# A hybrid attention and state-space layer on eight cores: c's row read once and spread by PE, small inputs moved behind weight panels

## The chip, the cores and the metric

The kernel runs on all 8 cores of one Trainium2 chip, as one program that each core executes on its own 64 tokens, without any exchange between cores. A core has five engines that run their own instruction streams: TensorE (PE) for matrix products, VectorE (DVE), ScalarE (ACT) and GpSimd (POOL) for element work, and SyncE (SP), which issues most of the transfers from device memory. The engines meet only in semaphores. The metric is the device time of the slowest core in microseconds; smaller is better.

## What is computed

One layer of a backbone over 512 latent tokens and 256 context tokens of width 1024. Cut to what matters here:

```
mod = silu(c) @ w_mod + b_mod                    # 1024 -> 6 x 1024, one row for all latent tokens
sh1, sc1, g1, sh2, sc2, g2 = split(mod)
h = rmsnorm(x) * (1 + sc1) + sh1                 # context tokens: the same with c_ctx
cq, ckv, kr, u, gates = split(h @ w_in)
a = attention(q from cq, k and v from ckv, kr; rotary tables)    # latent tokens see all tokens
s = glu(state_space(u; B, C, lambda))            # both directions over the tokens
x = x + g1 * ((sigmoid(ga) * a + sigmoid(gs) * s) @ w_out)
h2 = rmsnorm(x) * (1 + sc2) + sh2
x = x + g2 * (silu(conv3(h2 @ w_up).gate) * conv3(h2 @ w_up).value) @ w_down
```

All of it is float32. Each core computes keys, values and state inputs for all 768 tokens, and everything else for its own 64 tokens and their two neighbours (66 rows).

## The kernel before, in words

All weights come as panels of 128 partitions x 2048 numbers (1 MB), in the order of one list, `STREAM`: six mod1, ckv, kr, two mod1, two mod2, two u, fourteen mod2, two cq, ukv, two uq, eight gate, and then the late ones (wo, glu, wout, up, down). SP issues them in that order with `load(n)`, into a ring of buffers; `load(n)` first waits until the buffer's earlier panel is used up. Buffers 4 and 5 of the ring hold the two u panels for long, so mod2 turns in four buffers. One queue carries everything that SP issues, in the order in which it is issued.

The product `silu(c) @ w_mod` is made in two ways. The first third (shift and scale ahead of attention, panels mod1) is made by PE, with `cs`, the columns silu(c) and silu(c_ctx). The other two thirds (panels mod2) are made by DVE: each half panel holds 128 rows of w_mod's transpose, and `mod_panel` (L1190) multiplies it with `c_row`, silu(c) laid out in full on each of the 128 partitions, and sums along the row. So DVE needs `c_row` on all partitions. Before, SP reads c with a broadcast to 128 partitions (L504), and ACT applies silu to the whole tile (L782).

The order of the work on each engine is written out by hand. On PE: the first two mod1 products, the transposes of x, the other mod1 products, the latent products (L1643), the u tiles, cq, ukv, uq, gates, the transposes of keys (L1714), attention, state space, output, feed-forward. On DVE: constants, the scaling of x, the scaling of the transposed x by `gain1`, the 16 mod2 panels, one of four tables `BP`, the values, the key scaling that ends in `ksb`, and so on. On POOL: powers of lambda, the input matrix `BB` from `Bld`, the table `BP` of group 0, the table `E`, further tables, and the scaling of the queries in between (`qsb`, which needs DVE's `qst`).

Eleven small inputs are read as well. `Bld` and `CT` are the matrices B and C of the state space; `qkg` are two norm gains for queries and keys; `rope_own` and `rope` are rotary tables; `order`, `shift`, `seen`, `perm` and `row_mask` say how a core orders tokens and chunks. Before, SP issues all of them in one block between mod2's second panel and u's first one. Two semaphores count them, `consts_in` and `attn_in`.

## Time and profile before

| | us |
|---|---|
| median of 3 runs | 446.43 |
| lowest and highest of them | 445.07, 460.64 |
| profiled execution, its own time | 446.88 |
| its span on the slowest core (first to last instruction) | 445.0 |
| spans of the 8 cores | 441.0 to 445.0 |
| PE busy in the span | 365.3 |
| DVE busy | 295.5 |
| POOL busy | 221.1 |
| ACT busy | 163.5 |

The span is the time between the first and the last instruction of a core; the device time lies 1.9 us above it. A core moves 97.34 MB. Busy time of an engine says how much it had to do, not whether the end hangs on it: for that, the chain of waits is followed back from the last instruction.

### The profile page before, as it was taken

What the parts mean: (1) busy time and instruction counts of PE and PEld (TensorE: products, weight loads), DVE (VectorE), ACT (ScalarE), POOL (GpSimd) and SP (SyncE); (2) the same over time, 40 slices, a digit from 0 to 9 for tenths busy, and PEclk for the clock granted to TensorE, in tenths of its full rate; (3) what the DMA queues carried; (4) which work ended last, traced back from release to release, by engine and by line L of the source; (5) the groups of instructions that cost most, each with busy time, mean ns of one, the idle gap of its engine ahead of it and who ended that gap; (6) DMA issues with size and microseconds to landing.
All of it is one profiled execution on the core that took longest, in us unless ns stands there. A gap on an engine that the chain in (4) does not pass through costs nothing.

```text
span 445.0 us, 6765 instructions; the slowest of 8 cores (441.0 to 445.0 us)
## 1 busy us (share of the span) xinstructions
PE 365.3 (82%) x2487; PEld 241.4 (54%) x2487; DVE 295.5 (66%) x644; ACT 163.5 (37%) x365; POOL 221.1 (50%) x258
## 2 busy tenths in 40 slices
PE   0138799999991599969887849879997999999995
PEld 0017577544450245547467737735365878888731
DVE  6740276999899999951674999995326466666511
ACT  2466310511020133113565934312223656666320
POOL 1193099999999998999999990101000000000000
PEclk9999889999996599969999988989999999999999
DMA  8999969889994007520400251699999999999600
GB/s 207 300 355 281 346 219 340 323 282 303 286 302 157 1 0 267 205 96 0 143 2 1 60 147 33 152 264 338 340 342 344 348 345 338 323 345 339 249 1 24
DMA packets 22979, 97.34 MB, mean 219 GB/s; under 512 B 3584, under 2 KB 9568, under 8 KB 12962
## 3 DMA queue, kind: packets, MB, share of 16 engines
q1 hardware_dynamic: 22002, 95.20, 65.5%
q10 hardware_dynamic: 944, 1.70, 1.0%
q8 instruction: 20, 0.33, 0.3%
q14 instruction: 13, 0.11, 0.1%
HBM read 94.57 MB, written 2.33 MB: 218 GB/s over the span
## 4 chain that ended last, share of the span: by engine, by line
PE 40%; DVE 10%; issue 4%; ACT 2%; DVEq 0%; ACTq 0%
PE ps L1549 25%; PE ps L1935 4%; DVE W L1429 2%; PE ps L1725 2%; PE ps L1775 2%; PE ps L1916 2%; DVE W L1084 2%; PE ps L1714 2%; DVE SBD L1084 1%; DVE tmpB L1084 1%; DVE tmpA L1084 1%; PE ps L1861 1%; PE ps L1734 1%; PE ps L1834 1%; DVE ring_lo L480 1%
## 5 line engine op out<-in xcount | busy, mean ns | idle before, releaser
L1190 DVE SCALAR_TENSOR_TENSOR ring<-ring,c_row 128x1024 f32<-128x1024 f32 x32 | 51.3, 1624 | 10.1 <-DMA ring<-in_panels 9.5
L1092 DVE SCALAR_TENSOR_TENSOR cv<-ps,VEC,cv 128x64 f32<-128x64 f32 x88 | 23.0, 282 | 30.8 <-ACT cv L1055 29.3
L1549 PE MATMUL ps<-ring,h2T 128*67 128x256 f32 x176 | 41.7, 379 | 0.3 <-DVE ring_lo L480 0.3
L1549 PE MATMUL ps<-ring,xnT 128*128 128x512 f32 x96 | 41.5, 592 | 0.0
L1549 PE MATMUL ps<-ring,ckv 128*128 128x512 f32 x48 | 23.7, 652 | 14.9 <-DVE V L1088 14.6
L1549 PE MATMUL ps<-ring,hoT 128*66 128x256 f32 (+1 forms) x160 | 35.4, 380 | 0.0
L1591 PE MATMUL ps<-ring,cs 128*32 128x256 f32 x128 | 10.3, 447 | 26.8 <-DMA ring<-in_panels 26.0
L1549 PE MATMUL ps<-up_hi,h2T_hi 128*67 128x256 f32 x88 | 28.6, 325 | 2.9 <-DVE ring_lo L480 2.9
L1549 PEld LDWEIGHTS ps<-ring,xnT 128*128 128x128 f32 x96 | 18.2, 190 | 22.1 <-issue 22.0
L1549 PEld LDWEIGHTS ps<-ring,hoT 128*66 128x66 f32 x160 | 22.7, 143 | 12.1 <-issue 2.3
L1549 PEld LDWEIGHTS ps<-ring,h2T 128*67 128x67 f32 x176 | 22.8, 139 | 10.6 <-ACT Usb L1046 0.4
L1643 PE MATMUL ps<-kvw,xnT 128*128 128x288 f32 x96 | 26.2, 439 | 1.6 <-DVE xnT L1089 1.6
L480 DVE TENSOR_TENSOR ring_lo<-ring,up_hi 128x1024 fp32r<-128x1024 f32 x22 | 26.7, 1219 | 0.0
L1549 PEld LDWEIGHTS ps<-ring,ckv 128*128 128x128 f32 x48 | 9.8, 210 | 27.6 <-DVE V L1088 15.7
L1549 PE MATMUL ps<-ring_lo,h2T_hi 128*67 128x256 f32 x88 | 24.6, 279 | 0.0
L634 POOL TENSOR_TENSOR pt<-E,zp 128x512 f32<-128x512 f32 (+5 forms) x28 | 24.6, 877 | 0.0
L1549 PE MATMUL ps<-up_hi,h2T_lo 128*67 128x256 f32 x88 | 24.6, 279 | 0.0
L1643 PEld LDWEIGHTS ps<-kvw,xnT 128*128 128x128 f32 x96 | 19.8, 208 | 7.5 <-issue 1.6
L634 POOL TENSOR_TENSOR E<-E,zp 128x512 f32<-128x512 f32 (+5 forms) x28 | 22.8, 813 | 2.2
L761 POOL TENSOR_TENSOR gdiag<-ident,modb 128x1024 f32<-128x1024 f32 x2 | 3.8, 1902 | 39.3 <-PE ps L1861 25.1
L474 ACT ACTIVATE up_hi<-ring 128x1024 fp32r<-128x1024 f32 x22 | 23.1, 1052 | 0.0
L1046 ACT ACTIVATE Usb<-ps,row_scale 67x256 f32<-67x256 f32 x22 | 10.4, 471 | 34.3 <-PE ps L1549 34.3
(272 smaller groups left out, 868.6 us busy)
## 6 DMA issues: line engine op xcount, KB each, us to landing
ring<-in_panels SPq DMA_DIRECT2D x78, 1024.0 KB, 18.5
xall<-in_x SPq DMA_DIRECT2D x1, 2048.0 KB, 15.7
TTm<-kf_scratch SPq DMA_DIRECT2D x32, 64.0 KB, 3.3
u_scratch<-ust ACTq DMA_DIRECT2D x6, 256.0 KB, 7.1
ring<-in_panels SPq DMA_DIRECT2D x2, 768.0 KB, 11.0
ustage<-u_scratch SPq DMA_DIRECT2D x8, 192.0 KB, 3.9
ring<-in_panels SPq DMA_DIRECT2D x2, 576.0 KB, 9.8
xall<-in_ctx SPq DMA_DIRECT2D x1, 1024.0 KB, 20.4
```

Source lines behind the costliest of these rows:

```text
L474: act.activation(up_hi[f % 4][:, :], ring[SLOT[n]][:, PW // 2:], ACT.Copy).then_inc(up_hi_ready, 1)
L480: dve.tensor_tensor(ring_lo[SLOT[n]][:, PW // 2:], ring[SLOT[n]][:, PW // 2:], up_hi[f % 4][:, :].bitcast(F32), ALU.subtract).then_inc(up_ ...
L634: ch(pool.tensor_tensor(o_, x_.to_broadcast(shape), y_.to_broadcast(shape), ALU.mult))
L1046: act.activation(Usb[f % 3][:, :], own_bank("up", f)[0:ROWS + 1, 0:256], ACT.Identity, scale=row_scale[:, 0:1]).then_inc(up_read, 1)
L1084: return V_.tensor_tensor(o_, x_, y_, op)
L1092: return V_.scalar_tensor_tensor(out=o_, in0=x_, scalar=s, in1=y_, op0=op0, op1=op1)
L1190: ins = V_.scalar_tensor_tensor(out=w[:, i, :] if last else vjunk[:, :], in0=w[:, i, :], scalar=1.0, in1=c_[:, :], op0=ALU.mult, op1=ALU.m ...
L1429: ch(V_.tensor_tensor_scan(w, decays, w, 0.0, ALU.mult, ALU.add))
L1549: ins = pe.matmul(out_, w_, x_, start=(first and i == 0), stop=(last and i == len(wx) - 1))
L1591: ins = pe.matmul(bank[6 + p % 2][g:g + 32, 0:256], cs[:, k, :], w[:, k, :], start=k < 4, stop=k >= 4)
L1643: ins = pe.matmul(bank[t][:, 0:KVL + ROPE], xnT[:, k, P * t:P * t + P], kvw[:, k, :], start=k == 0, stop=k == KD - 1)
L1935: ins = pe.matmul(bank[4][OWN * half:OWN * half + OWN, :], actT[:, k, :], w[:, kk, 512 * half:512 * half + 512], start=k == 0, stop=k == K ...
```

## The change

The row of c is read once, into partition 0 (4 KB). ACT applies silu to that one row. PE spreads it: a product of a column of ones with one row gives that row on all 128 partitions, 512 columns at a time, so two products fill two banks of PSUM, and ACT copies them to `c_row`. PE waits for that copy ahead of the transposes of x, which use the same banks.

The block of small inputs is taken apart. `Bld` goes ahead of mod2's first panel, `CT` ahead of mod2's fifth, `qkg`, `rope_own` and `rope` ahead of cq's first, the other five ahead of gate's first. The rotary tables are now counted by `attn_in` (four transfers), the rest by `consts_in` (five), and DVE's two waits stand as one wait behind the scaling of the queries.

```diff
--- before.py
+++ after.py
@@ -390,7 +390,7 @@
             "consts_ready cs_ready sumsq1 sty_ready xs_ready xs_A xT_mm xT_A xT_D xoT_mm xoT_ready")
         mod1_pe, mrow_ready, mod1_T, gain1_ready, gain2_ready, mod2_used = sems(
             "mod1_pe mrow_ready mod1_T gain1_ready gain2_ready mod2_used")
-        c_in, c_row_ready = sems("c_in c_row_ready")
+        c_in, c_spread, c_row_ready = sems("c_in c_spread c_row_ready")
         h_A, h_D, hoT_ready, msel_ready, cs_zero = sems("h_A h_D hoT_ready msel_ready cs_zero")
         lat_read, sq_lat, lat_T, ckv_read, kr_ready = sems("lat_read sq_lat lat_T ckv_read kr_ready")
         cq_sq, cq_read, cqn_ready, cq_T, cqT_ready, uq_sq, uq_read, qst_ready, q_ready = sems(
@@ -501,24 +501,27 @@
                 sp.dma_start(ring[SLOT[n]][:, 0:w], a["panels"][n][:, 0:w]).then_inc(raw_in[SLOT[n]], 16)
 
             sp.dma_start(VEC[:, :], a["vectors"]).then_inc(vec_in, 16)
-            sp.dma_start(c_row[:, :], a["c"].rearrange("(o n) -> o n", o=1).to_broadcast([P, D])).then_inc(c_in, 16)
+            sp.dma_start(c_row[0:1, :], a["c"].rearrange("(o n) -> o n", o=1)).then_inc(c_in, 16)
             load(0)
             sp.dma_start(xall[:, CT_N:, :], a["x"].rearrange("(t p) n -> p t n", p=P)).then_inc(x_in, 16)
             sp.dma_start(xall[:, 0:CT_N, :], a["ctx"].rearrange("(t p) n -> p t n", p=P)).then_inc(ctx_in, 16)
             sp.dma_start(x1[:, :], a["x_own"]).then_inc(own_in, 16)
             for n in range(1, N_LATE):
-                if n == N_OF["u"][0]:
+                if n == N_OF["mod2"][0]:
                     sp.dma_start(Bld[:, :, :, :], a["b"]).then_inc(b_in, 16)
+                if n == N_OF["mod2"][4]:
                     sp.dma_start(CT[:, :, :, :, :], a["c_states"]).then_inc(cst_in, 16)
-                    sp.dma_start(order[:, :, :], a["order"]).then_inc(consts_in, 16)
+                if n == N_OF["cq"][0]:
                     for r, name in enumerate(("q_norm_g", "k_norm_g")):
                         sp.dma_start(qkg[:, r, :], a[name].rearrange("(o n) -> o n", o=1).to_broadcast([P, QK])).then_inc(attn_in, 16)
+                    sp.dma_start(rope_own[:, :], a["rope_own"]).then_inc(attn_in, 16)
+                    sp.dma_start(rope[:, :, :], a["rope"].rearrange("(t p) n -> p t n", p=P)).then_inc(attn_in, 16)
+                if n == N_OF["gate"][0]:
+                    sp.dma_start(order[:, :, :], a["order"]).then_inc(consts_in, 16)
                     sp.dma_start(shift[:, :], a["shift"].rearrange("(o n) -> o n", o=1).to_broadcast([P, 3])).then_inc(consts_in, 16)
                     sp.dma_start(seen[:, :], a["seen"]).then_inc(consts_in, 16)
                     sp.dma_start(perm[:, :], a["perm"]).then_inc(consts_in, 16)
                     sp.dma_start(row_mask[:, :], a["row_mask"]).then_inc(consts_in, 16)
-                    sp.dma_start(rope_own[:, :], a["rope_own"]).then_inc(consts_in, 16)
-                    sp.dma_start(rope[:, :, :], a["rope"].rearrange("(t p) n -> p t n", p=P)).then_inc(consts_in, 16)
                 load(n)
             sp.wait_ge(k_T, 2 * H)
             for i in range(3):
@@ -727,8 +730,7 @@
             shq, shr = [ROWS, H, QK], [ROWS, H, ROPE // 2]
             r1, r2 = qsb[:, :, NOPE:NOPE + 16], qsb[:, :, NOPE + 16:]
             co, si = rope_own[:, None, 0:16].to_broadcast(shr), rope_own[:, None, 16:].to_broadcast(shr)
-            pool.wait_ge(attn_in, 32)
-            pool.wait_ge(consts_in, 16 * 7)
+            pool.wait_ge(attn_in, 64)
             pool.wait_ge(uq_read, 2)
             pool.wait_ge(qst_ready, 1)
             ch.step(tt(qsb[:, :, :], qsb[:, :, :], qst[:, 0, :, None].to_broadcast(shq), ALU.mult))
@@ -779,9 +781,11 @@
                            ACT.Silu).then_inc(cs_ready, 1)
 
             act.wait_ge(c_in, 16)
-            act.activation(c_row[:, :], c_row[:, :], ACT.Silu).then_inc(c_row_ready, 1)
+            act.activation(c_row[0:1, :], c_row[0:1, :], ACT.Silu).then_inc(cs_ready, 1)
             act.wait_ge(sin_arg, 1)
             act.activation(TMP[:, 10:12, :], TMP[:, 8:10, :], ACT.Sin).then_inc(sin_done, 1)
+            act.wait_ge(c_spread, 1)
+            act.activation(c_row[:, :], ps[:, 0:2, :].rearrange("p a n -> p (a n)"), ACT.Copy).then_inc(c_row_ready, 1)
 
             def mod1_row(p):
                 act.wait_ge(mod1_pe, p + 1)
@@ -925,7 +929,7 @@
                     exp(i + 1)
                 if i == 5:
                     act.wait_ge(utok_in, 16 * L)
-                    act.wait_ge(consts_in, 16 * 7)
+                    act.wait_ge(consts_in, 16 * 5)
                     group_order(0, (1,))
 
             def diagonal_blocks(b):
@@ -1257,8 +1261,6 @@
             ts(cqs[:, :], cqs[:, :], own_st[:, 4:5]).then_inc(cqn_ready, 1)
 
 
-            V_.wait_ge(attn_in, 32)
-            V_.wait_ge(consts_in, 16 * 7)
 
             def cp1_part(i):
 
@@ -1303,6 +1305,7 @@
             rsqrt(qst[:, 0, :], own_st[:, 8:16], qst[:, 1, :], last=qst_ready)
 
 
+            V_.wait_ge(attn_in, 64)
             kg = qkg[:, 1, :]
             ks, rk = stq[:, 0], stq[:, 1]
             shk, shn, shr = [P, NT, H], [P, NT, H, NOPE], [P, NT, H, ROPE]
@@ -1598,10 +1601,14 @@
                 ins.then_inc(mod1_T, 1)
 
 
-            pe.wait_ge(cs_ready, 1)
+            pe.wait_ge(consts_ready, 1)
+            pe.wait_ge(cs_ready, 2)
+            for half in range(2):
+                ins = pe.matmul(bank[half][:, :], ones[0:1, :], c_row[0:1, 512 * half:512 * half + 512], start=True, stop=True)
+            ins.then_inc(c_spread, 1)
             for p in range(2):
                 mod1_products(p)
-            pe.wait_ge(consts_ready, 1)
+            pe.wait_ge(c_row_ready, 1)
             pe.wait_ge(xs_ready, TT_N)
             for k in range(KD):
                 if k >= 3:
@@ -1835,7 +1842,7 @@
                                                 Win_[b][:, r, d, m, 64 * g2:64 * g2 + 64], u_[:, 2 * m + g2, :], start=True, stop=True)
                 ins.then_inc(v_mm, 1)
 
-            pe.wait_ge(consts_in, 16 * 7)
+            pe.wait_ge(consts_in, 16 * 5)
             turn_u(0, 0)
             turn_bp(0)
             turn_u(0, 1)
```

On SP's queue, in the stretch from mod1's last two panels to gate's first, the small inputs stand in one block before and in four places now. Names with `ring` are weight panels, the number is the buffer's.

```order
 L501 DMA ring_49<-in_panels 128x2048 [waits mod1_pe]
 L501 DMA ring_50<-in_panels 128x2048 [waits mod1_pe]
+L511 DMA Bld<-in_b 128x512
 L501 DMA ring_51<-in_panels 128x2048 [waits mod1_pe]
 L501 DMA ring_52<-in_panels 128x2048 [waits mod1_pe]
-L511 DMA Bld<-in_b 128x512
-L512 DMA CT<-in_c_states 128x1024
-L513 DMA order<-in_order 96x192
...
-L519 DMA row_mask<-in_row_mask 67x1
-L520 DMA rope_own<-in_rope_own 66x32
-L521 DMA rope<-in_rope 128x4x32
 L501 DMA ring_53<-in_panels 128x2048 [waits mod1_pe]
```

The eleven inputs stood between mod2's second panel (`ring_52`) and u's first (`ring_53`); now nothing stands there, and `Bld` stands two panels earlier.

On ACT, at the start of the program, the rows before are these, from silu of c's row to the first square of x (`junk`).

```order
L782 ACTIVATE c_row<-c_row 128x1024 [waits c_in]
L784 ACTIVATE TMP<-TMP 128x64 [waits sin_arg]
L788 ACTIVATE mrow<-ps 128x256 [waits mod1_pe]
L796 ACTIVATE junk,stv<-xall 128x1024 [waits x_in,consts_ready]
```

And now these.

```order
L784 ACTIVATE c_row<-c_row 1x1024 [waits c_in]
L786 ACTIVATE TMP<-TMP 128x64 [waits sin_arg]
L788 ACTIVATE c_row<-ps 128x1024 [waits c_spread]
L792 ACTIVATE mrow<-ps 128x256 [waits mod1_pe]
L800 ACTIVATE junk,stv<-xall 128x1024 [waits x_in,consts_ready]
```

The silu works on one partition, and a copy out of PSUM stands between the sine and the first copy of a mod1 product.

On PE, the program now starts with these rows; the first two are new, and the wait for `c_row_ready` ahead of the transposes is.

```order
L1607 MATMUL ps<-c_row,ones 128x512 [waits cs_ready,consts_ready]
L1607 MATMUL ps<-c_row,ones 128x512
L1594 MATMUL ps<-ring_49,cs 32x256 [waits raw_in0]
L1594 MATMUL ps<-ring_49,cs 32x256 x7
L1594 MATMUL ps<-ring_50,cs 32x256 [waits raw_in1]
L1594 MATMUL ps<-ring_50,cs 32x256 x7
L1617 MATMUL ps<-ident,xall 128x128 [waits xs_ready,c_row_ready]
```

The two spreading products stand ahead of the first mod1 product, and nothing else on PE is moved.

## Rows read from the trace of the kernel before

**Rows 1.** The chain of waits up to 200 us: start us, us, what.

```profile
193.72 2.66 PE ps L1714 x12
```

**Rows 2.** Waits, 0 to 210 us: who <- for whom: us in total, times, longest.

```profile
PE ps L1549 <- DVE V L1088: 15.2, 1, 15.2
...
DVE ring L1190 <- DMA ring<-in_panels: 11.3, 5, 8.8
...
PE ps L1714 <- DVE ksb L1084: 3.3, 1, 3.3
...
POOL qsb L561 <- DVE qst L1092: 2.2, 1, 2.2
```

**Rows 3.** DVE in order of time, mod2's stretch: start us, us, instruction [idle before].

```profile
58.38 1.64 DVE L1190 SCALAR_TENSOR_TENSOR ring<-ring,c_row 128x1024 f32<-128x1024 f32 x1
...
73.49 1.67 DVE L1190 SCALAR_TENSOR_TENSOR ring<-ring,c_row 128x1024 f32<-128x1024 f32 x1 [8.80 <-DMA ring<-in_panels]
...
123.12 0.92 DVE L1084 TENSOR_TENSOR modb<-modb,VEC 128x32 f32<-128x32 f32 x1
```

**Rows 4.** SP's transfers in order of time: start of issue us, us to issue.

```profile
13.65 19.09 SPq L501 DMA_DIRECT2D ring<-in_panels  x1
...
42.45 0.44 SPq L511 DMA_DIRECT2D Bld<-in_b  x1
...
47.87 5.69 SPq L519 DMA_DIRECT2D row_mask<-in_row_mask  x1
...
59.39 0.97 SPq L501 DMA_DIRECT2D ring<-in_panels  x2
```

**Rows 5.** All engines in order of time, the start and PE's products.

```profile
8.34 1.06 ACT L782 ACTIVATE c_row<-c_row 128x1024 f32<-128x1024 f32 x1 [4.70 <-DMA c_row<-in_c]
...
16.81 1.06 ACT L796 ACTIVATE junk<-xall 128x1024 f32<-128x1024 f32 x1 [3.48 <-DMA xall<-in_x]
...
49.03 1.07 PE L1591 MATMUL ps<-ring,cs 128*32 128x256 f32 x16 [1.52 <-DMA ring<-in_panels]
...
78.95 7.03 PE L1549 MATMUL ps<-ring,xnT 128*128 128x512 f32 x16
...
123.08 2.79 PE L1549 MATMUL ps<-ring,hoT 128*66 128x192 f32 x16 [1.45 <-DMA ring<-in_panels]
```

(A float32 product stands as two records, so x16 are eight products.)

**Rows 6.** Stretches: us, busy of the engines, PE's clock, DMA share, GB/s.

```profile
3.00:7.00 4.00, 0.00 (x0) 0.00 (x0) 3.05 (x17) 0.44 (x2) 0.00 (x0) 1.00 0.96 144
8.00:11.00 3.00, 0.04 (x4) 0.07 (x7) 2.56 (x15) 1.20 (x2) 0.00 (x0) 1.00 0.94 366
...
54.00:62.00 8.00, 8.00 (x27) 6.00 (x28) 7.93 (x13) 3.75 (x7) 6.62 (x6) 0.79 0.31 87
...
88.00:94.00 6.00, 6.00 (x15) 2.66 (x14) 5.97 (x7) 1.35 (x4) 5.70 (x7) 1.00 0.65 210
94.00:120.00 26.00, 26.00 (x62) 11.59 (x61) 22.83 (x44) 2.39 (x4) 24.59 (x28) 1.00 1.01 333
```

**Rows 7.** Groups of DVE, 73.4 to 91 us, then 93 to 108 us.

```profile
L1190 DVE SCALAR_TENSOR_TENSOR ring<-ring,c_row 128x1024 f32<-128x1024 f32 x9 | 18.4, 2071 | 8.9 <-DMA ring<-in_panels 8.8
...
L1190 DVE SCALAR_TENSOR_TENSOR ring<-ring,c_row 128x1024 f32<-128x1024 f32 x11 | 13.5, 1257 | 0.2
```

**Rows 8.** POOL in order of time, from `Bld` to the end of the first table.

```profile
55.30 0.78 POOL L561 TENSOR_TENSOR BB<-Bld,TMP 128x256 f32<-128x256 f32 x1 [12.20 <-DMA Bld<-in_b]
...
69.40 1.10 POOL L634 TENSOR_TENSOR BP<-BB,LP 128x512 f32<-128x512 f32 x1
...
88.81 2.13 POOL L661 TENSOR_TENSOR BP<-BP,pt 128x512 f32<-128x512 f32 x1
```

**Rows 9.** Stretches behind mod2, columns as in the other stretches.

```profile
154.00:156.00 2.00, 2.00 (x4) 0.84 (x3) 2.00 (x5) 0.66 (x2) 1.92 (x2) 0.50 0.00 0
168.00:190.00 22.00, 22.00 (x99) 13.06 (x97) 20.39 (x48) 5.27 (x13) 18.81 (x27) 1.00 0.58 210
124.00:193.60 69.60, 49.40 (x179) 26.52 (x177) 67.27 (x103) 14.07 (x40) 64.77 (x57) 0.90 0.44 151
```

## The prediction

> **What bounds the kernel now.** I read the chain of waits first. Its oldest piece is a PE instruction, the transpose of the keys (L1714) at 193.72 us [rows 1]; all that comes later runs from there. The view of the waits says for whom that instruction waited: 3.3 us for DVE's `ksb` [rows 2]. So the question for the first 194 us is what DVE was doing. Followed backwards, DVE is busy 67.3 of the 69.6 us from 124 us to `ksb` [rows 9]: key and query scaling, the value copies (PE waits 15.2 us for the first of them [rows 2]), the second table of `BP`. Ahead of that stand the 16 mod2 panels, 32 halves of L1190, from 58.38 to 123.12 us [rows 3], and in them is DVE's one large hole: five waits for panels, 11.3 us in all, 8.8 of it one wait that ends at 73.49 us [rows 2, 3]. Ahead of 58.38 the clock is set by the transfers: the last mod1 panel is waited for and lands at 49.03 us [rows 5], and everything up to mod2 hangs on it.
>
> The reader is to see three facts. First, the hole is not lack of bandwidth: from 54 to 62 us the 16 DMA engines are busy 31% of the time at 87 GB/s, against 333 GB/s at 94 to 120 us [rows 6]. Second, the reason is the SP queue: from 42.45 us it issues eleven small inputs; `row_mask` alone holds it from 47.87 us for 5.69, `rope_own` and `rope` behind it fill the rest until the next panel goes out at 59.39 us [rows 4]. Third, the start: from 3 to 7 us the engines are busy 96% of the time but move 144 GB/s, and the broadcast row of c is in at 8.34 us, when 366 GB/s begin [rows 5, 6].
>
> After 194 us nothing waits for anything the change touches. POOL waits 2.2 us for DVE's `qst` [rows 2], so it does not set the pace either.
>
> **The change part by part.**
>
> *Row of c, 512 KB to 4 KB.* The stretch of 4 us at 144 GB/s moved 0.576 MB. Without 0.520 MB of it, 0.056 MB at 366 GB/s takes 0.2 us, so at most 3.8 us go. If the slow rate belongs to the start of any transfer and not to the broadcast, only the bytes go: 0.520 MB at 366 GB/s, 1.4 us. I take 3.5, near the upper end, because the rate changes from 144 to 366 just where c's row has landed and the panel behind it follows [rows 5, 6]. It counts in full: transfers are saturated up to mod1's last panel, which PE waits for at 49.03 us.
>
> *The two products.* They run once, in front of the first mod1 product. Eight 512-column products take 7.03 us in the trace [rows 5], 0.9 us each, so two cost 1.8 us, and 3.5 if PE is slow then. Silu on one partition has the same 1024 columns, 1.06 us [rows 5]. With c's row in at about 3.5 us, PE is done by 8 us. The copy out of PSUM on ACT stands behind the sine and in front of the first `mrow`; 1.1 to 1.3 us by the 1024-column row. ACT began its squares at 16.81 us after 3.48 idle [rows 5]; at 16.81 - 3.5 = 13.3 us they find it just free. Cost zero, cover about 2 us; without the cover up to 1.3 us. Behind the waiting copy on ACT stand only `mrow` and the squares.
>
> *The small inputs.* `Bld` now goes in front of mod2's first panel, the two u panels follow mod2's second at once. Front: DVE reaches mod2 at 58.38 - 3.5 = 54.9 us. Two panels took it from 58.38 to 73.49 - 8.80 = 64.7, 6.3 us, so it wants the third at 61.2. When does that land? Mod1's last panel at 49.0 - 3.5 = 45.5, `Bld` 0.26 MB (0.8 us), five panels of 1.049 MB at 333 GB/s (3.15 us each, 15.8 us): 62.1. The wait of 8.8 us shrinks to 0.9, worth 7.9 us.
>
> `CT` goes out two panels later, needed past 150 us. `qkg` and the rotary tables move in front of cq, the rest in front of gate's first panel. Those places can cost SP what the slow ones cost now, 59.39 - 47.87 = 11.5 us. In front of cq, SP comes by when mod2's last panel has been issued, four panels ahead of its use: near 113 - 4 x 3.15 = 100 us, and PE wants cq at 123.08 - 3.5 = 119.6 [rows 5]. In front of gate, SP comes by when u ends, near 119 us, and uq and gate run 9.8 us before 168 to 190 [rows 9], from 158 on. I cost both at nothing; without that cover it would be 11.5 us of late cq.
>
> *POOL.* It waits 12.2 us for `Bld` up to 55.30 [rows 8]. With `Bld` ahead of the mod2 panels it starts near 46.5, 9 us sooner, and its first `BP` table, 69.40 to 90.9 us, moves to about 58. Before, 4.1 us of it fell into DVE's hole; now all of it lies beside mod2. A mod2 half takes 2071 ns beside these operations and 1257 ns beside POOL's short ones [rows 7]. So 4.1 us more of table hits two more halves: 2 x 0.81 = 1.6 us lost. From below: none lost, if POOL's start in the quiet time gives it back. From above: the table itself is slowed too and meets four halves more than now, 3.3 us. I take 1.6.
>
> The Trainium skill, "SBUF — State Buffer", section "Who interferes with whom", says that a DVE instruction with two SBUF inputs and a GpSimd instruction that reads SBUF exclude each other for a whole instruction. By the row, 0.81 us are lost per half; by that rule it would be one POOL operation, 1.10 us [rows 8], and the term 2.2 instead of 1.6. The trace lies a little below the rule.
>
> *Can the transfers follow?* This is the second bound on the same gain. Idle transfer time before mod2's last panel: 8 us x 69% = 5.5, and 6 us x 35% = 2.1 at 88 to 94 us [rows 6]. With the start that is 3.5 + 7.6 = 11.1 us, the most that can go; and as DVE waits for four late panels even now (11.3 - 8.8 = 2.5 us [rows 2]), the transfers allow no more. DVE's sum stays under this.
>
> **Sum.** 3.5 + 7.9 - 1.6 = 9.8 us at DVE's end of mod2. From there the order of work is unchanged to 193.7 us and beyond, late panels are released by work that moves with it, and I find nothing that stays behind. The profiled execution took 446.88 us (span 445.0); minus 9.8 gives 437.1. The median of the runs shown is 0.45 lower, 446.43, so the forecast is 436.6 us.
>
> **The rivals.**
>
> *Only the bytes of c count.* The front gives 1.4 instead of 3.5: 7.7 us, 438.7. For it: every kernel's first transfers might be slow. Against it: the engines are 96% busy in that stretch, not waiting.
>
> *The shift is eaten on the way.* POOL's wide operations cost the 3.3 us, or the transfers keep the 2.1 us of idle time and something of the small inputs' time: 6 to 7 us, 440.
>
> *The block was not the small inputs.* SP was also held 19.09 us at the 128 KB kr panel [rows 4], with only panels ahead of it. If it is the number of queued panels that holds it, u would be held in the same way and only the 3.5 us of the front remain: 443. Against it: at 54 to 62 us the transfers were at 31% [rows 6], and a queue that is full of panels for all engines does not run dry.
>
> The Trainium skill, "DMA: Bandwidth & Descriptors", section "Why a DMA increments its semaphore by 16 and not by 1", says that a transfer goes over the largest number of engines up to 16 that divides its outermost size. For 67 rows that is one engine, for 66 eleven. That agrees with a block at `row_mask`, right behind `perm`, and with 31% busy; it also says that the change moves this block and does not remove it. By it the same 11.5 us would come in front of cq and gate; with the cover named above the time stays 436.6.
>
> *The other side: PE's clock.* PE stands still 15.2 us before the first value copy, and just after that, at 154 to 156 us, it is granted 0.50, the lower of its two levels (1.2 GHz), while 168 to 190 us run at 1.00, 2.4 GHz [rows 9]. PE is 22.0 us busy there, with uq and gate. The gap moves, since PE is 3.5 us early and DVE 9.8. Should the clock stay at the lower level through that stretch, it would cost 22 us, and the result would be 446.4 - 9.8 + 22 = 459 less what DVE's side hides (about 3 us of gap): 455. It decides from 10 us at the lower level on. Against it: in the trace the upper level is back before 168 us, behind a longer gap than the change leaves.
>
> **How the numbers follow.** Forecast 0.57 (434.5 to 438.0), bytes only 0.17, eaten 0.15, block stays 0.07, clock 0.03, and 0.01 for the rest. The range runs from 433.5 (all of 11.1 us and the small inputs' own transfer time) to 442.0, which leaves out the block and the clock. Two per cent of 446.43 is 8.9 us, about what a measurement can tell from no change; the line is at 437.5. Of the forecast some nine parts in ten lie below it, of the two next cases a tenth: faster 0.54, same 0.43, slower 0.03.
>
> **What would show it.** In the profile of the changed kernel: c's row on ACT near 3.5 us; first square near 13 us; PE's wait for the last mod1 panel near 45.5; DVE's first L1190 near 55 and a wait of about 1 us, not 8.8, for the third panel; 54 to 62 us at over 300 GB/s; mod2's end near 113; L1714 near 184. If the first square comes at 15.4, the row of c was mis-sized. If more than twelve of DVE's halves take over 1.9 us (nine in the first 18 us behind the hole take 2.07 now [rows 7]), POOL has eaten it. If uq and gate are longer than 22 us, it is the clock. The forecast is wrong in kind if mod2's end moves by 10 us and the span does not.

## The result and the profile after

The changed kernel took 443.31 us, the median of six runs, against 446.15 for the kernel before in six; the ratio of the two is 0.9937, 95% interval 0.9914 to 0.9959. Run twice more on other chips it gave 0.9908 (0.9879 to 0.9937) and 0.9927 (0.9907 to 0.9948). The ratios leave out executions in which some cores were granted a lower clock, here the 460.64 us of the kernel before and one of 470.19 us of the changed one. So the change makes the kernel 3 to 4 us faster, some 0.8%, well inside the two per cent below which the prediction would speak of the same time. The forecast was 436.6 us and its range, 433.5 to 442.0, does not hold the time: of 9.8 us forecast about a third is there.

The profile shows that much of what the prediction said about the first 124 us happened. These are the rows that answer to [rows 5] and [rows 3], in order of time, on core 3, the slowest of this profile (the rows before are those of core 0, the slowest there): start us, us, instruction, idle before.

```profile
3.51 1.04 ACT L784 ACTIVATE c_row<-c_row 1x1024 f32<-1x1024 f32 x1
8.65 1.01 ACT L788 ACTIVATE c_row<-ps 128x1024 f32<-128x1024 f32 x1
16.35 1.06 ACT L800 ACTIVATE junk<-xall 128x1024 f32<-128x1024 f32 x1 [4.46 <-DMA xall<-in_x]
...
47.55 1.07 PE L1594 MATMUL ps<-ring,cs 128*32 128x256 f32 x16 [0.89 <-DMA ring<-in_panels]
...
58.27 1.74 DVE L1194 SCALAR_TENSOR_TENSOR ring<-ring,c_row 128x1024 f32<-128x1024 f32 x1
...
63.75 1.23 DVE L1194 SCALAR_TENSOR_TENSOR ring<-ring,c_row 128x1024 f32<-128x1024 f32 x1
...
114.00 0.27 DVE L1088 TENSOR_TENSOR modb<-modb,VEC 128x32 f32<-128x32 f32 x1
```

The row of c is in at 3.5 us instead of 8.3, the third mod2 panel begins without a wait at 63.75 instead of 73.49, and mod2 ends at 114.0 instead of 123.1. But ACT's first square comes 0.46 us earlier, not 3.5 (1.2 at the median core, 16.8 to 15.6), and mod2's first panel begins where it did. The stretches, as in [rows 6] and [rows 9] (us, busy of PE, PEld, DVE, ACT, POOL, PE's clock, DMA share, GB/s), show the hole in the transfers filled:

```profile
3.00:7.00 4.00, 2.31 (x3) 1.16 (x4) 3.06 (x17) 1.37 (x3) 0.00 (x0) 1.00 0.78 201
8.00:11.00 3.00, 1.94 (x17) 0.60 (x16) 2.55 (x15) 1.17 (x2) 0.00 (x0) 1.00 0.94 272
54.00:62.00 8.00, 8.00 (x29) 6.04 (x28) 7.93 (x10) 1.54 (x3) 6.55 (x7) 0.82 0.99 340
```

From 54 to 62 us 340 GB/s move instead of 87. The waits up to 210 us, as in [rows 2] (who <- for whom: us in total, times, longest), tell what came in its place:

```profile
POOL BP L637 <- DMA CT<-in_c_states: 8.2, 1, 8.2
...
PE ps L1721 <- DVE ksb L1088: 5.8, 1, 5.8
...
PE ps L1712 <- POOL qsb L564: 4.8, 1, 4.8
...
DVE ring L1194 <- DMA ring<-in_panels: 3.6, 4, 1.3
PE ps L1552 <- DVE V L1092: 2.8, 1, 2.8
```

DVE's waits for panels fell from 11.3 to 3.6 us, and PE's wait for the first value copy from 15.2 to 2.8. Three things are new. POOL waits 8.2 us for `CT` ahead of its `BP` table, which reads no `CT`. PE waits for POOL: 4.8 us for `qsb`, ahead of the transposes of q. All eight cores of this profile have that wait, of 0.3 to 6.1 us, two and five of them in the two later profiles of the changed kernel, and none before. And POOL's wait of 2.2 us for `qst` is gone from the list. The chain of waits (start us, us, what) has the transposes of the keys 6 us earlier than [rows 1], not 10:

```profile
187.73 2.79 PE ps L1721 x12
```

Where the rest went shows in DVE's small operations on q, 66x8 elements each. First core 1 of the kernel before, then core 1 of the changed one (duration ns min/median/max, first and last start us).

```profile
L1092 DVE SCALAR_TENSOR_TENSOR qst<-qst x6: 161/164/1245, 175.1 to 177.8; 66x8 f32<-66x8 f32 x6
L1084 DVE TENSOR_TENSOR qst<-qst,own_st x3: 161/161/163, 176.4 to 177.6; 66x8 f32<-66x8 f32 x3
```

```profile
L1096 DVE SCALAR_TENSOR_TENSOR qst<-qst x6: 164/1106/1257, 163.3 to 169.7; 66x8 f32<-66x8 f32 x6
L1088 DVE TENSOR_TENSOR qst<-qst,own_st x3: 161/164/1139, 164.4 to 169.5; 66x8 f32<-66x8 f32 x3
```

The same operations begin 12 us earlier and take 6.4 us from first to last start instead of 2.7. An operation of 0.16 us takes 1.1 to 1.26. What stands beside them is POOL's `cp_table(0)`. Here are its last two operations on core 3; POOL takes up the scaling of q directly behind them, at 173.48 us:

```profile
170.71 1.21 POOL L637 TENSOR_TENSOR pt<-CT,LP 128x576 f32<-128x576 f32 x1
172.00 1.40 POOL L684 TENSOR_TENSOR CP<-CP,pt 128x576 f32<-128x576 f32 x1
```

### The profile page after: what moved, and what is told of

The parts are those of the page before. It is cut to its first block, busy times and chain, and to the rows that moved or that the text cites. A ratio compares the mean times of both kernels' runs of the same rounds, so it can differ in the third digit from the quotient of the medians.

```text
span 441.3 us, 6774 instructions; the slowest of 8 cores (435.4 to 441.3 us)
## 1 busy us (share of the span) xinstructions
PE 372.0 (84%) x2491; PEld 244.7 (55%) x2491; DVE 296.8 (67%) x644; ACT 164.2 (37%) x366; POOL 217.2 (49%) x258
## 3 DMA queue, kind: packets, MB, share of 16 engines
q1 hardware_dynamic: 21860, 94.68, 65.5%
## 4 chain that ended last, share of the span: by engine, by line
PE 41%; DVE 10%; issue 4%; ACT 2%; DVEq 0%; ACTq 0%
PE ps L1552 26%; PE ps L1942 4%; PE ps L1732 2%; DVE W L1432 2%; PE ps L1782 2%; PE ps L1923 2%; DVE W L1088 2%; PE ps L1721 2%; DVE SBD L1088 1%; DVE tmpA L1088 1%; DVE tmpB L1088 1%; PE ps L1868 1%; PE ps L1741 1%; PE ps L1841 1%; DVE ring_lo L480 1%
## 5 line engine op out<-in xcount | busy, mean ns | idle before, releaser
L1194 DVE SCALAR_TENSOR_TENSOR ring<-ring,c_row 128x1024 f32<-128x1024 f32 x32 | 48.1, 1524 | 4.2 <-DMA ring<-in_panels 3.6
L1552 PE MATMUL ps<-ring,h2T 128*67 128x256 f32 x176 | 43.4, 391 | 0.3 <-DVE ring_lo L480 0.3
L1552 PEld LDWEIGHTS ps<-ring,h2T 128*67 128x67 f32 x176 | 23.6, 143 | 11.3 <-issue 1.1
L1552 PE MATMUL ps<-ring,ckv 128*128 128x512 f32 x48 | 22.8, 631 | 3.4 <-DVE V L1092 2.8
L637 POOL TENSOR_TENSOR E<-E,zp 128x512 f32<-128x512 f32 (+5 forms) x28 | 24.6, 877 | 2.2
L1594 PE MATMUL ps<-ring,cs 128*32 128x256 f32 x128 | 10.3, 447 | 15.6 <-DMA ring<-in_panels 14.8
L637 POOL TENSOR_TENSOR BP<-BB,LP 128x512 f32<-128x512 f32 x12 | 18.6, 1549 | 9.0 <-DMA CT<-in_c_states 8.2
## 6 DMA issues: line engine op xcount, KB each, us to landing
ustage<-u_scratch SPq DMA_DIRECT2D x8, 192.0 KB, 4.2
```

Of the source, the lines that this page charges most:

```text
L637: ch(pool.tensor_tensor(o_, x_.to_broadcast(shape), y_.to_broadcast(shape), ALU.mult))
L1194: ins = V_.scalar_tensor_tensor(out=w[:, i, :] if last else vjunk[:, :], in0=w[:, i, :], scalar=1.0, in1=c_[:, :], op0=ALU.mult, op1=ALU.m ...
L1552: ins = pe.matmul(out_, w_, x_, start=(first and i == 0), stop=(last and i == len(wx) - 1))
L1594: ins = pe.matmul(bank[6 + p % 2][g:g + 32, 0:256], cs[:, k, :], w[:, k, :], start=k < 4, stop=k >= 4)
```

## The experiments

The table gives, for each kernel's profiled run, the start of some steps in us, the median over the eight cores: end of mod1's last product, mod2's first and third panel on DVE, the end of mod2's rows, the first value copy `V`, POOL's scaling of q (`qsb`), the transposes of k, the gate products (PE's products of `gdiag` with `ones`, ahead of the output), the span. The time is the ratio of timed runs to the kernel before on the same chip, with its 95% interval. The three rows of the changed kernel show how far single profiles differ: 2 us at mod1's end already.

| kernel | mod1 end | mod2 | 3rd panel | mod2 end | V | q | k | gate | span | ratio |
|---|---|---|---|---|---|---|---|---|---|---|
| before | 49.7 | 56.7 | 73.1 | 121.8 | 150.8 | 177.7 | 193.1 | 302.7 | 442.2 | 1 |
| changed | 48.4 | 58.1 | 63.1 | 113.6 | 139.7 | 171.5 | 186.8 | 298.0 | 437.4 | 0.9937 (0.9914-0.9959) |
| again | 50.5 | 60.8 | 65.7 | 117.0 | 143.9 | 174.1 | 189.6 | 299.2 | 439.4 | 0.9908 (0.9879-0.9937) |
| after3 | 50.6 | 60.8 | 65.7 | 117.3 | 143.9 | 174.4 | 190.1 | 302.0 | 441.5 | 0.9927 (0.9907-0.9948) |
| e_crow | 49.8 | 57.5 | 73.1 | 122.2 | 150.8 | 177.7 | 193.6 | 302.5 | 443.3 | 0.9992 (0.9971-1.0014) |
| e_inputs | 50.2 | 60.0 | 65.7 | 117.1 | 144.7 | 174.7 | 190.6 | 300.2 | 440.8 | 0.9957 (0.9938-0.9975) |
| e_small | 51.3 | 60.4 | 67.5 | 117.9 | 144.8 | 177.6 | 192.7 | 302.3 | 442.6 | 0.9971 (0.9948-0.9994) |
| e_bldearly | 50.9 | 58.4 | 65.6 | 117.0 | 143.2 | 174.5 | 189.9 | 299.1 | 438.9 | 0.9925 (0.9895-0.9954) |
| e_bbwait | 50.5 | 57.9 | 65.0 | 118.7 | 144.1 | 178.1 | 193.0 | 302.8 | 443.1 | 1.0003 (0.9982-1.0024) |
| e_ctwait | 50.3 | 61.0 | 68.9 | 117.1 | 146.2 | 172.5 | 188.3 | 297.4 | 437.8 | 0.9884 (0.9855-0.9912) |
| ctwait2 | 50.2 | 61.0 | 69.3 | 117.6 | 146.6 | 172.6 | 188.5 | 298.0 | 438.0 | 0.9874 (0.9845-0.9903) |
| e_qfirst | 49.2 | 58.9 | 64.2 | 116.4 | 142.7 | 166.2 | 182.0 | 303.5 | 443.7 | 1.0062 (1.0042-1.0081) |
| e_split | 51.0 | 61.2 | 66.3 | 116.4 | 143.1 | 168.4 | 191.1 | 301.6 | 442.0 | 0.9971 (0.9934-1.0008) |
| e_splitct | 49.8 | 60.3 | 68.2 | 115.9 | 145.1 | 169.3 | 192.0 | 303.6 | 443.6 | 1.0036 (1.0010-1.0062) |
| e_late2 | 49.8 | 59.7 | 65.3 | 116.5 | 143.3 | 168.5 | 184.4 | 299.1 | 439.9 | 0.9913 (0.9883-0.9944) |
| e_latect2 | 49.7 | 60.0 | 67.5 | 117.3 | 146.2 | 170.4 | 186.3 | 301.3 | 441.1 | 0.9959 (0.9933-0.9985) |
| np_before | 50.7 | 57.5 | 73.6 | 122.5 | 144.9 | 169.4 | 184.9 | 286.8 | 426.8 | 0.9666 (0.9640-0.9692) |
| np_after | 50.4 | 60.7 | 65.5 | 112.5 | 137.6 | 160.4 | 176.2 | 280.0 | 420.4 | 0.9494 (0.9469-0.9518) |

**The two halves of the change.** `e_crow` has the changed row of c and its products, with every input where the kernel before has it (DVE's wait for them stands where the changed kernel has it); `e_inputs` has the moves alone.

```
e_inputs, in the changed kernel:
-sp.dma_start(c_row[0:1, :], ...)            # 4 KB, and two products
+sp.dma_start(c_row[:, :], ...to_broadcast([P, D]))
```

> The changed row of c alone: 4 KB and two products, with every input where the kernel before has it. Theory A (the row of c was mis-sized in the forecast: 3.5 us was forecast, the two traces show 1.2 to 1.3 at the first square and at the end of mod1): first square at about 15.6 us, end of mod1 about 48.4, and the time 1.0 to 1.5 us below the kernel before, 445. Theory B (the row of c is worth what was forecast, and the moved inputs took 2 us of it back early in the queue): first square near 13.3, time 3 to 3.5 us below, 443.

> The moved inputs alone, with the row of c broadcast as in the kernel before. Theory A (about 1.2 us of the changed kernel's gain is the row of c, the rest is the moves): the hole between mod2's second and third panel is gone, the third begins near 64 us instead of 73, V still begins about 10 us earlier, but the transposes of k only about 5 earlier, and the time is 444 to 445.5. Rival (the moves alone give nothing, all of the changed kernel's gain comes from the row of c): 446.

The row of c alone gives nothing that can be told from zero: 0.9992, with 1.3 us of gain as the far end of the interval, and mod1 ends at 49.8 us against 49.7. Its products wait only 0.71 us for the first panel, on core 1 (start us, us, instruction, idle before):

```profile
9.18 1.08 PE L1593 MATMUL ps<-ring,cs 128*32 128x256 f32 x8 [0.71 <-DMA ring<-in_panels]
```

That is 2 us earlier than the 11.15 us of the same core before, and 40 us later nothing of it is left: mod1's end lies at 48.4 to 51.3 in all kernels, whichever row of c they have. From 8 to 50 us the transfers run at a share of 0.99 to 1.00 in all of them, and their rate differs from profile to profile: 330 GB/s at the median core before, 314 in `e_crow`, which over 42 us is 0.67 MB, more than the 0.52 MB that the row of c saves. What sets the rate is not shown. The moves alone are worth 0.9957, most of the gain, though `V` and k came 6 and 2.5 us earlier and not the 10 and 5 expected. The 1.0 to 1.5 us expected for the row of c lie at the edge of the interval or beyond it.

**Which inputs made the hole.** `e_small` puts `Bld` and `CT` back behind mod2's second panel and leaves only the nine small inputs moved.

```
-if n == N_OF["mod2"][0]:   # Bld
-if n == N_OF["mod2"][4]:   # CT
+if n == N_OF["u"][0]:      # Bld and CT
```

> The changed kernel with Bld and CT back at their old place behind mod2's second panel; only the nine small inputs stay moved. Theory A (the hole was made by the small inputs' 67 and 17 rows in the queue's way, not by the two large ones; and mod2 began 1.4 us later in the changed kernel since Bld's earlier landing put GpSimd's work beside VectorE's transposed rows): no hole, third panel of mod2 at 65 to 69 us (the two large ones stand ahead of it), first panel of mod2 at about 56, GpSimd's BP tables at 67 to 69, the end of mod2 at 113 to 116, and the time within 1.5 us of the changed kernel. Rival F (the large inputs made most of the hole): the third panel at 71 us or later, V at 147 or later, and the time 2 us or more above the changed kernel.

No hole: the third panel at 67.5 us, and 333 GB/s from 54 to 62 us (core 1):

```profile
54.00:62.00 8.00, 6.65 (x20) 5.03 (x21) 7.86 (x16) 4.91 (x8) 5.41 (x6) 0.68 1.01 333
```

So the nine small inputs were the block. But mod2 began at 60.4 us, not 56, and POOL gets `Bld` at 56.3 us, scales q at 177.6, and k is as late as before, 192.7, although `V` is as early as in the changed kernel. The BP tables begin at 74.6 us, not at the 67 to 69 expected, and the time is 2.8 us above the changed kernel on the same chip (0.9971 against 0.9908), not within 1.5. This was the first sign that k does not follow `V`.

**Does the start of mod2 count?** In the changed kernel mod2 begins 10 us behind mod1's end instead of 7. `e_bldearly` issues `Bld` ahead of mod1's last two panels, `e_bbwait` holds POOL's work on `Bld` back until DVE is done with `hoT`.

```
e_bldearly:
-if n == N_OF["mod2"][0]:
+if n == N_OF["mod1"][6]:   # Bld
e_bbwait, on GpSimd:
 pool.wait_ge(b_in, 16)
+pool.wait_ge(hoT_ready, 1)
```

> The changed kernel with Bld issued two weight panels earlier, ahead of mod1's last two. Theory B: GpSimd's work on Bld falls into the time in which VectorE waits for mod1, so xnT's rows take 3.2 us and mod2 begins 7 us behind mod1's end; but mod1 itself ends about 1.5 us later, by Bld's bytes, and CT's landing stays, so that V begins 0 to 2 us earlier and the time is 0 to 2 us below the changed kernel. Rival (landing of the panels): mod2 begins 10 us behind mod1's end as before, all else 1.5 us later.

> The changed kernel with one wait added: GpSimd begins its work on Bld only when VectorE is done with hoT, and no longer at Bld's landing. Nothing else moves, and GpSimd waited 9 to 10 us for CT behind that work, so it has the time. Theory B (GpSimd's work on Bld beside VectorE's rows xnT and hoT is what makes mod2 begin 10 us behind mod1's end and not 7): xnT's eight operations back at 3.2 us from 5.5, mod2 begins 7 us behind mod1's end, its first six or so rows take 1.5 to 1.6 us instead of 1.2, and GpSimd's BP tables begin within 1 us of 68 to 70; the time 0 to 2 us below the changed kernel. Rival (the start of mod2 hangs on its panels' landing): mod2 begins no earlier, and the time stays or rises by 1 us.

Both bring the start back: mod2 7.5 and 7.4 us behind mod1's end. With `Bld` early, core 1 (rows in order of time):

```profile
50.81 3.26 DVE L1093 TENSOR_SCALAR xnT<-xnT,gain,modb 128x256 f32<-128x256 f32 x8
...
63.21 1.23 DVE L1194 SCALAR_TENSOR_TENSOR ring<-ring,c_row 128x1024 f32<-128x1024 f32 x1 [2.96 <-DMA ring<-in_panels]
```

`xnT` takes 3.3 us (5.5 in the changed kernel on this core), and DVE then waits 2.96 us for the third panel, where the changed kernel waited for nothing: the panel lands when it lands, so the 3 us that DVE loses ahead of it cost nothing. `e_bbwait` is the sharper result. It pushes POOL's chain back, since its work on `Bld` begins 8 us later and takes 18 us beside mod2's rows, where it takes 9.6 in the quiet of `e_bldearly`, and q, k and the time are those of the kernel before, with `V` 7 us earlier. The gain of up to 2 us that I expected of either did not come: `e_bldearly` is as fast as the changed kernel (0.9925). I had expected the BP tables at 68 to 70 us; they began at 76.1. Core 5 of this run had the stream early: its mod2 ended at 114.16 us and it still scaled q at 176.34.

```profile
114.16 0.19 DVE L1089 TENSOR_TENSOR modb<-modb,VEC 128x32 f32<-128x32 f32 x1
...
174.87 1.40 POOL L685 TENSOR_TENSOR CP<-CP,pt 128x576 f32<-128x576 f32 x1
176.34 1.47 POOL L564 TENSOR_TENSOR qsb<-qsb,qst 66x768 f32<-66x768 f32 x1
```

q's scaling follows POOL's last table operation at once. POOL's chain sets q here, wherever DVE stands.

**POOL's chain moved.** `e_ctwait` moves POOL's wait for `CT` to the step that reads it; `e_qfirst` puts `cp_table(0)` behind q and `e_table(1)`; `e_split` puts one half of it directly behind q; `e_late` puts that half behind `e_table(1)`; `e_splitct` and `e_latect` add the moved wait.

```
e_ctwait:                      e_late:
-pool.wait_ge(cst_in, 16)      -cp_table(0)
 bp_table(0)                   +cp_table(0, (0,))
 ...                            (scaling of q)
+pool.wait_ge(cst_in, 16)       e_table(1)
 cp_table(0)                   +cp_table(0, (1,))
                                cp_table(2)
```

> The changed kernel with one wait moved: GpSimd's wait for CT stands ahead of cp_table(0), the first step that reads CT, and no longer ahead of bp_table(0), which reads only BB. Theory A (GpSimd's chain is held by the landing of CT at 67 us, and lies beside VectorE's small work on q later because of that): the BP tables begin at 59 to 60 us instead of 67.9, cp_table(0) near 146 instead of 154, GpSimd's scaling of q near 165 instead of 171.5, the transposes of k 3 to 6 us earlier than in the changed kernel, and the time 438 to 441; more of mod2's rows then meet GpSimd's, which may take 1 to 2 us of it back. Rival C (VectorE and the transposes of k are set by something other than GpSimd): GpSimd is 8 us early and the time stays at 443.

> The changed kernel with cp_table(0) moved behind the rotation and scaling of q on GpSimd's queue, ahead of cp_table(2). Theory A (VectorE's small operations on q, 8.8 us on one core against 2.8 before, each wait out a wide operation of cp_table(0), and q is late for the same reason): the chain of small operations is back to about 3 us, the transposes of q begin at 170 to 172 instead of 178.9, the end of k's scaling and the transposes of k at 179 to 182 instead of 186.8, and the time is 437 to 440. Rival C (the small operations are not what delays k): the transposes of k stay within 1.5 us of 186.8 and the time is 443. Rival D (the CP tables are then late for their readers behind the transposes): the transposes are early, and the gain is lost before the diagonal blocks; time 443 or above.

> The changed kernel with one half of cp_table(0) (d = 1, about 8 us of GpSimd) moved behind the scaling of q, and the other half left ahead of it, so that GpSimd neither works beside VectorE's small operations on q nor idles 11 us for them as it did with the whole table moved. Theory A (the small operations beside GpSimd's wide ones held q and k back, and a GpSimd that idled was what then cost more than it gave): GpSimd waits at most 3 us for q, scaling of q begins at 165 to 168 instead of 171.5, the transposes of k at 181 to 184 instead of 186.8, the gate products at 294 to 296 instead of 298.0, and the time is 2 to 4 us below the changed kernel. Rival C (the stretch from 200 to 300 is set by GpSimd's tables alone, so that whatever k gains is lost there): the transposes of k come early and the gate products stay at 298; no change against the changed kernel.

> Both: the half table moved, and the wait for CT moved from ahead of bp_table(0) to ahead of cp_table(0). Theory A with contention in mod2 (GpSimd 8 us earlier costs mod2's rows and V 5 to 6 us, as it did when the wait alone was moved): V near 146, transposes of k at 186 to 188, and the time equal to the half table alone or up to 3 us above it. Rival E (what counts is how early GpSimd's chain ends): the gate products are earlier than with the half table alone, and the time 1 to 3 us below it.

The wait alone: POOL begins its table at 60.7 us instead of 68 to 70, and DVE pays for it, `V` at 146.2 instead of 143.9; q and k come some 1.5 us earlier than in the two later runs of the changed kernel. That is less than I expected: cp_table(0) begins at 150.5 us and not near 146, q at 172.5 and not near 165. `e_qfirst` brings k to 182.0, as theory A has it, and loses it all: POOL idles 11 us for `qst`, and the gate products come at 303.5 (rival D). `e_split` has q at 168.4, near the 165 to 168 expected, and k at 191.1, later than the changed kernel: now the half table lies beside DVE's small operations on k. Core 1:

```profile
176.68 0.38 DVE L1089 TENSOR_TENSOR stk<-stk,stq 128x48 f32<-128x48 f32 x1
177.09 3.25 DVE L1097 SCALAR_TENSOR_TENSOR stq<-stk,stq 128x48 f32<-128x48 f32 x1
180.38 1.45 DVE L1097 SCALAR_TENSOR_TENSOR stk<-stq 128x48 f32<-128x48 f32 x1
181.86 1.26 DVE L1089 TENSOR_TENSOR stk<-stk,stq 128x48 f32<-128x48 f32 x1
```

Operations of 0.2 to 0.4 us take 1.3 to 3.3. This part of theory A failed because I looked at the operations on q alone. `e_splitct`, with the moved wait added, has k at 192.0 and a time 2.9 us above `e_split` (1.0036 against 0.9971), at the upper end of what was expected; k at 186 to 188 did not come. `e_late` was made to keep the half table away from k's operations too.

> The changed kernel with one half of cp_table(0) behind e_table(1), once more, since TensorE had a lowered clock in the first try. Theory G (GpSimd's chain up to q sets k's transposes): q's scaling at 168 to 169, k's transposes at 183.5 to 185 against 189.6 and 190.1; time 2 to 4 us below the changed kernel. Rival C: k's transposes at 189 to 191.

> The same with the wait for CT ahead of cp_table(0), once more. Theory G: q's scaling at 169 to 170, k's transposes at 184.5 to 186, time 2 to 4 us below the changed kernel, equal to the kernel beside it within 1.5 us. Rival C: k at 188 to 190, time as with the wait alone moved.

A first run of both told nothing on this (`e_late` came out at 1.0082, interval 1.0015 to 1.0149): TensorE was granted some 0.8 from 50 to 200 us there, and uq came at 166.9 us. In the second k is at 184.4, as forecast, and the small operations are short again (core 1, ns min/median/max):

```profile
L1097 DVE SCALAR_TENSOR_TENSOR qst<-qst x6: 161/161/164, 168.3 to 169.9; 66x8 f32<-66x8 f32 x6
```

But the gate products stay at 299.1 and the time at 0.9913, that of the changed kernel and not 2 to 4 us below it. `e_latect2`, with the moved wait, is no better: k at 186.3, near the 184.5 to 186 expected, and 0.9959. Why the moved wait gains with the whole table and not with half of it is open. The stretch between (core 1, columns as above) for `after3` and then `e_late2`:

```profile
225.00:302.00 77.00, 62.71 (x922) 50.25 (x921) 65.02 (x125) 36.91 (x81) 39.15 (x29) 0.93 0.48 145
```

```profile
225.00:302.00 77.00, 59.55 (x859) 47.68 (x858) 68.35 (x113) 31.13 (x68) 46.11 (x31) 0.89 0.43 119
```

POOL has 7 us more of its tables in it, and DVE is busy 3.3 us longer with fewer instructions (113 against 125). PE was also granted 0.89 instead of 0.93 there, and how much of the loss is that is not known. Each of DVE's eight scans takes 2206 ns instead of 1949:

```profile
L1432 DVE TENSOR_TENSOR_SCAN W<-decay,W 128x768 f32<-128x768 f32 x8 | 15.3, 1949 | 0.1
```

```profile
L1433 DVE TENSOR_TENSOR_SCAN W<-decay,W 128x768 f32<-128x768 f32 x8 | 17.3, 2206 | 0.1
```

**POOL's wide work taken away.** If POOL's operations eat the gain, it must come back when they are gone from both kernels. `np_before` and `np_after` leave out most of the wide work of `bp_table` and `cp_table`: two of six operations stay whole, four work on a quarter, so the tables are not the reference's.

```
 mul(re, br, lr, sh)
+mul(im, bi, lr, sh)
+sh = [P, 1, 8, GC]
+re, im, t1, br, bi, lr, li = (v[:, 0:1] for v in (re, im, t1, br, bi, lr, li))
 mul(t1, bi, li, sh)
 ...
-mul(im, bi, lr, sh)
```

> The kernel before with most of GpSimd's wide table work left out: in bp_table and cp_table the first product of each output is whole and the other four operations of the six work on one pair of four, so these tables are not the reference's. It is the base for the kernel beside it. All theories: mod2's 32 rows take less than their 50.8 us, since fewer of them stand beside GpSimd; the hole of 8 to 9 us between mod2's second and third panel is still there; the time is 8 to 20 us below the kernel before.

> The changed kernel with the same work left out of GpSimd's tables. Theory A (half of what the closed hole gives is taken back because VectorE's rows, V and small operations on q move onto GpSimd's wide operations): with those gone the transposes of k are 8 to 10 us earlier than in np_before, and the time is 7 to 9 us below it, against 4 to 5 with the tables whole. Rival C (the rest is lost to something that has nothing to do with GpSimd, such as VectorE's own order, the stream's rate or TensorE's clock): the difference stays at 4 to 5 us, and k's transposes at 6.

The two ratios, taken on one chip, are 0.9666 and 0.9494: 7.7 us apart, where the whole kernels on that chip are 3.3 apart (`after3`, 0.9927). k's transposes are 8.7 us apart. So with the tables whole some 4 us are lost to POOL's wide work. The two kernels take away the length of POOL's chain and the contention with DVE together, and do not tell one from the other. The waits of `np_after`, core 1, show POOL with room again, which it did not have in the changed kernel (0.2 us on this core):

```profile
POOL qsb L564 <- DVE qst L1100: 3.1, 1, 3.1
```

**The changed kernel again, and the best version beside it on one chip.**

> The changed kernel itself, once more, so that the three kernels beside it stand against it on one chip. Both theories: a ratio of 0.992 to 0.996 to the kernel before; the moved wait for CT gave 0.988 on another chip, and only a run on one chip tells whether that is a gain over the changed kernel.

> The changed kernel with the wait for CT ahead of cp_table(0), once more, beside the changed kernel itself on one chip. Theory A (GpSimd 8 us earlier gives 2 to 3 us behind k and costs as much in mod2): the same time as the changed kernel within 1 us. Rival: it is faster by 1.5 to 2.5 us, as the two ratios 0.988 and 0.994 from different chips suggest.

> The changed kernel itself, in five rounds: ratio to the kernel before between 0.990 and 0.996, which settles whether the gain is 2 or 4 us.

The ratios are 0.9874 (0.9845 to 0.9903) for the moved wait and 0.9927 (0.9907 to 0.9948) for the changed kernel: the moved wait is 2.4 us better, and with the first run, 0.9884, it is the fastest whole version of this study, 5 to 6 us below the kernel before. That speaks for the rival. Theory A had the loss about right, since `V` is 2.3 to 2.7 us later than in `again` and `after3`, and the gain behind it too low: from `V` to k it is 42 us instead of 46. The two intervals lie side by side without overlap, so the gain is likely, and small. `again`, at 0.9908, came out just below the 0.992 expected.

## Why the prediction was wrong, by its steps

- **Small inputs, the hole: right in kind.** Predicted: the wait of 8.8 us shrinks to 0.9. On core 3 no wait is left at the third panel, DVE's panel waits fell by 7.7 us, and mod2 ended 9.1 us earlier there. `e_small` shows that the small inputs made the block. At the median core, against the 9.8 us forecast, mod2's end moved by 8.2 us in the first profile of the changed kernel and by 4.8 and 4.5 in the two later ones. What is missing lies ahead of the hole: mod2 began at 58.1, 60.8 and 60.8 us against 56.7 before, and not 3.5 us earlier.
- **Row of c: mis-sized.** 3.5 us forecast, its bounds 1.4 to 3.8; the first square moved by 0.5 to 1.2, mod1's end by nothing in `e_crow`, whose time was 0.9992 of the kernel before. Both bounds took every byte saved at the start for time gained at 49 us, behind 40 us of transfers at a share of 1.00 whose rate varies by more than that. The sign I gave for this, the first square at 15.4 us, came: 15.6 at the median core of the first profile, 16.3 and 16.2 in the later ones.
- **The products: right.** On core 3 they run from 4.7 to 8.5 us, nearer the 3.5 us named for a slow PE than the 1.8, and the copy on ACT stands at 8.65 us for 1.01; both are hidden.
- **Small inputs at their new places: the cost held, the block came along.** `rope_own` took SP 0.49 us of issue on core 3, against 5.31 before, but `row_mask` took 0.5 to 5.6 us on the cores of the three profiles, against 1.5 to 5.7 before. And the transfers have a new hole behind the inputs in front of cq. On core 1, columns as above, the kernel before and `after3`:

```profile
112.00:120.00 8.00, 8.00 (x20) 3.61 (x19) 6.34 (x9) 0.60 (x1) 7.61 (x8) 1.00 1.01 303
```

```profile
112.00:120.00 8.00, 8.00 (x20) 3.46 (x20) 6.92 (x11) 0.60 (x1) 7.61 (x8) 1.00 0.30 57
```

  At the median core the share of this stretch is 0.77, 0.72 and 0.55 in the three profiles of the changed kernel, and 1.01 before and in `e_crow`, which leaves the inputs in place. By the Trainium skill, "DMA: Bandwidth & Descriptors", section "Why a DMA increments its semaphore by 16 and not by 1", a transfer goes over the largest number of engines up to 16 that divides its outermost size. The prediction took from it that the block moves and does not go away; the new hole agrees with that, though how many engines a transfer used was not read from a trace. The forecast cover held in the main: cq's first product waits 2.0 to 2.3 us for its panel instead of 1.3, and begins at 122.8, 125.4 and 125.1 us against 122.2 before, not at 119.6; PE then still waits 2.9 to 5.6 us for `V`. Which of the small transfers makes the hole was not tried.
- **POOL's start: wrong.** I wrote that its first table "moves to about 58". It began at 68.90, because a wait for `CT` stands ahead of it in the queue, and the change issues `CT` four panels later in the stream (two u, two mod2; "two panels later" in the prediction counts mod2 alone), at 48.8 to 51.1 us instead of 43.7. I had costed `CT` as "needed past 150 us", by its first reader and not by its first waiter.
- **The failed step: "so it does not set the pace either".** This was said of POOL's wait of 2.2 us for `qst` [rows 2]. A wait is room of its own length, at the median core 1.8 us: once DVE comes earlier by more, POOL's chain is last. In the changed kernel `V` is 6.9 to 11.1 us earlier and the wait is 0.2 to 0.5. q is earlier by that room and by what POOL's own chain gave: its start at `cp_table(0)` moved by 0 to 1.8 us (155.8 before, 154.0, 155.7 and 155.9 in the three profiles), and the table took 18.0 to 18.4 us instead of 20.0. So q moved by 3.3 to 6.2 and k by 3.0 to 6.3. `e_bbwait` gives the converse: chain later, `V` early, k and the time as before. `np_after` gives the rest: with the wide work out of POOL's tables 7.7 us arrive, near the 7.9 forecast for the hole, and with it 3.3.
- **The term for POOL: too small and in the wrong place.** I looked for its price in mod2's wide rows (1.6 us). None came there: the 32 rows took 48.2 to 48.9 us against 50.9 before, with as many halves over 1.9 us as before (9), since the first table stayed at 68 to 70 us. Where it did move, to 60 us in `e_ctwait` and `ctwait2`, the rows took 52 us and 12 halves were that long. In the changed kernel the price is behind mod2, in DVE's small operations on q. From uq's first product to k's transposes it is 25.6 us before, 30.8, 28.8 and 29.8 in the changed kernel, and 23.0 and 23.7 in the two kernels without wide tables: 3 to 5 us against 0.7. The Trainium skill, "SBUF — State Buffer", section "Who interferes with whom", says that a DVE instruction with two SBUF inputs and a GpSimd instruction that reads SBUF contend for a port pair that is an exclusive lock; by it such a small operation costs the rest of one of POOL's, and the trace agrees (0.16 us alone, 1.06 to 1.26 beside operations of 1.21).
- **PE's clock: the rival did not come.** 156 to 180 us ran at 0.99, and 154 to 156 us, at 0.50 on core 0 before, ran at 1.00. What may be left is small: k to the end of the span takes 249.1 us before and 250.6, 249.8 and 251.4 after. PE now waits 5.8 us for `ksb` instead of 3.3 and is granted 0.50 at 186 to 190 us. That this is the cause was not tried.

Of the forms of failure that I named, the last came, in part: mod2's end moved and the span did not follow.

## What to carry to other kernels

When the critical engine gains, read every other engine's wait for it as that engine's slack: behind the shortest one the next chain takes over. The rest arrives only as far as that chain moves too; here the slack was 1.8 us and 3.0 to 6.3 arrived. A moved transfer is due at the first wait for it in each queue, not at its first reader. Small transfers that held up the stream may do so again where they are moved to, so their new place needs cover. And chains of tiny VectorE operations belong where GpSimd has no wide work; an operation of 0.16 us beside one of 1.2 us costs the latter, and moving the wide work only helps if it lands where neither engine is late.

## What the runs showed of the hardware that I had not expected

GpSimd pays too: its 14 operations on `Bld` took 9.6 us in the quiet (`e_bldearly`) and 18 us beside mod2's rows (`e_bbwait`), 1.60 us instead of 0.62 for most of those on 128x256. The rate of the stream at a share of 1.00 differs by some 5% between cores and profiles (from 8 to 50 us 321 to 326 GB/s in the first profile of the changed kernel, 306 to 317 in the second), which over 42 us is 0.4 MB and more. The same issue of `row_mask` took SP anything from 0.5 to 5.6 us on the eight cores of one profile (`after3`).
